# Hybrid attention layer: moving a three-piece tile's last scores behind the projection in the B units, and the v split ahead of the unit's last jobs

### Which function is being tuned?

```python
def fox_attend(q, cq, qpos, k, v, ck, kpos):
    s = jnp.einsum('bqhd,bshd->bhqs', q, k) * (DH_A ** -0.5)
    decay = ...                      # cumulated log forget values
    p = jax.nn.softmax(jnp.where(mask, s + decay, -jnp.inf), axis=-1)
    return jnp.einsum('bhqs,bshd->bqhd', p, v)

def diff_attend(q, qpos, k, v, kpos, lam):
    s = jnp.einsum('bqhmd,bshmd->bhmqs', q, k) * (DH_B ** -0.5)
    s = jnp.where(mask, s - slopes * dist, -jnp.inf)
    p = jax.nn.softmax(s, axis=-1)
    a = p[:, :, 0] - lam * p[:, :, 1]
    return jnp.einsum('bhqs,bshe->bqhe', a, v)

x1 = x + (sigmoid(gate_a) * (oa @ w_oa) + sigmoid(gate_b) * (subln(ob) @ w_ob)) @ w_out
y  = x1 + (silu(a) * b) @ w_down     # [a|b] = causal conv of rms_norm(x1) @ w_up
```

### Which lines change?

Three things change. In B units, the third score piece of tile 8 and its exponentials are now placed behind the job that stands in slot (2, 0) (a third of the v projection, or in the last unit a third of the gate projection), and the combination of tile 8 behind the first scores of tile 4; before, they stood ahead of the job, and the combination ahead of tile 4's scores. The low part of the cached values is no longer put off to the next flush, but done by VectorE where ScalarE does the high part. The split of v (high part on ScalarE, low part on VectorE) is placed ahead of the unit's last jobs, which are a third of a gate projection (G12) and the transposes of the output (OT0 to OT2).

```diff
-    later = {"VS0": [("VB",)], "CS0": [("VCL",)], **({...} if nxt else {})}
+    later = {"VS0": [("VB",)], **({...} if nxt else {})}
...
             plan.append(("C", TILES[n + 1]))
-        if split_tail and kind == "B":
-            act_flush()
-            scores(n + 1, 2)
-            plan.append(("E", TILES[n + 1]))
         flush()
         jobs((n, 0))
-        if split_tail and kind == "A":
+        if split_tail:
             scores(n + 1, 2)
         if kind == "A":
             plan.append(("T", i, 1))
-        if split_tail and kind == "A":
+        if split_tail:
             plan.append(("E", TILES[n + 1]))
-        if kind == "B" and n < 4:
+        if kind == "B" and n < 4 and not split_tail:
             plan.append(("C", TILES[n + 1]))
         act_flush()
         scores(n + 2, 0)
         if kind == "A":
             plan.append(("AV", i, 0))
+        elif split_tail:
+            plan.append(("C", TILES[n + 1]))
         flush()
...
     plan.append(("OFIN",))
-    jobs("end")
     if nxt:
         plan.append(("SPLIT", 2))
+    jobs("end")
...
-                elif it[0] == "VCL":
+                elif it[0] == "VC":
                     dve.wait_ge(S["vch_d"], u + 1)
                     scaled_rest(vc_hl[:, :, 1, :], vc_raw, c_scale, vc_hl[:, :, 0, :])
```

More of the change, by code:

```diff
@@ L81, in unit_plan @@
     then = {"CS0": [("VC",)], **({"KT2": [("H", "FIRST")], "VT2": [("ROOT",)]} if nxt else {})}
-    later = {"VS0": [("VB",)], "CS0": [("VCL",)], **({"V2": [("VA",)], "VT2": [("RD",)], "G02": [("SCALE",)], "KT2": [("L", "FIRST")]} if nxt else {})}
+    later = {"VS0": [("VB",)], **({"V2": [("VA",)], "VT2": [("RD",)], "G02": [("SCALE",)], "KT2": [("L", "FIRST")]} if nxt else {})}
     for a, b in WEIGHTS_AFTER[nxt].items():
```

### What did one profiled run look like?

One profiled execution on the slowest core, in us unless ns is written; L12 is line 12 of the kernel. 1 busy time (PEld: TensorE's weight loads), 2 busy tenths in 40 slices (PEclk: granted clock), 3 DMA queues, 4 the chain that ended last, 5 costly groups with the idle time before them and its releaser, 6 DMA issues.

```text
span 1951.9 us, 32629 instructions
## 1 busy us (share of the span) xinstructions
PE 1828.5 (94%) x11988; PEld 1518.7 (78%) x11988; DVE 1083.9 (56%) x2204; ACT 758.9 (39%) x1329; POOL 109.2 (6%) x183
## 2 busy tenths in 40 slices
PE   5979999999999999998799989999999999999997
PEld 4868888888887878787699986667986669766697
DVE  4535454545456465657655458785247762477621
ACT  3535555554545555565412234442013331133311
POOL 3010100101010101010000000000000000000011
PEclk9979999999999999999799999999999999999999
DMA  6040422414140404033243211111111111111121
GB/s 222 24 135 23 129 72 57 143 46 144 35 121 21 129 21 135 21 113 128 87 135 112 89 55 33 54 43 54 43 35 51 43 49 49 44 43 46 48 84 46
DMA packets 153834, 144.75 MB, mean 74 GB/s; under 512 B 7880, under 2 KB 133938, under 8 KB 153760
## 3 DMA queue, kind: packets, MB, share of 16 engines
q1 hardware_dynamic: 135168, 78.29, 14.3%
q0 software_dynamic: 18592, 65.46, 9.6%
HBM read 112.61 MB, written 31.11 MB: 74 GB/s over the span
## 4 chain that ended last, share of the span: by engine, by line
PE 81%; DVE 7%; ACT 4%; issue 4%; DMA 3%; POOL 0%; DVEq 0%; ACTq 0%; SPq 0%; POOLq 0%
PE bank L718 46%; PE psS L718 18%; PE psO L718 11%; PE psT L906 2%; DMA gate<-gate_scr 2%; ACT pT_h L1085 1%; PE bank L778 1%; DVE sc L1685 1%; DVE m_a L1783 1%; PE psT L718 1%; DVE m_b L1783 1%; ACT sc L1270 0%; PE psT L747 0%; DMA x_tm<-in_x_prompt 0%; PE bank L830 0%
## 5 line engine op out<-in xcount | busy, mean ns | idle before, releaser
L718 PE MATMUL bank<-xn_hi,w_h 128*128 128x364 f32 (+1 forms) x952 | 325.8, 342 | 18.5 <-DVE xn_lo L1478 11.7
L718 PE MATMUL bank<-xn_lo,w_h 128*128 128x364 f32 (+1 forms) x952 | 314.6, 330 | 0.0
L718 PE MATMUL bank<-xn_hi,w_l 128*128 128x364 f32 (+1 forms) x952 | 314.4, 330 | 0.0
L718 PEld LDWEIGHTS bank<-xn_hi,w_h 128*128 128x128 f32 x952 | 180.8, 190 | 32.6 <-issue 23.0
L718 PEld LDWEIGHTS bank<-xn_lo,w_h 128*128 128x128 f32 x952 | 180.9, 190 | 0.0
L718 PEld LDWEIGHTS bank<-xn_hi,w_l 128*128 128x128 f32 x952 | 180.6, 190 | 0.0
L718 PE MATMUL psS<-x_h,wf_l 128*128 128x364 f16 (+1 forms) x528 | 167.5, 317 | 0.0
L718 PE MATMUL psS<-x_h,wf_h 128*128 128x364 f16 (+1 forms) x528 | 167.5, 317 | 0.0
L718 PE MATMUL psS<-x_l,wf_h 128*128 128x364 f16 (+1 forms) x528 | 167.5, 317 | 0.0
L1401 ACT ACTIVATE ct<-u,vecs 128x1090 f32<-128x1090 f32 x44 | 57.1, 1297 | 258.9 <-DVE u L1901 233.4
L1085 ACT ACTIVATE w_h<-wraw 128x1024 fp32r<-128x1024 f32 x81 | 85.1, 1051 | 161.6 <-PE psO L718 161.6
(11 more groups left out here) (356 smaller groups left out, 4102.1 us busy)
## 6 DMA issues: line engine op xcount, KB each, us to landing
wraw<-in_w_up SPq DMA_DIRECT2D x44, 512.0 KB, 3.7
wraw<-in_w_in SPq DMA_DIRECT2D x41, 512.0 KB, 3.7
gate<-gate_scr POOLq DMA_DIRECT2D x16, 544.0 KB, 4.5
wraw<-in_w_down SPq DMA_DIRECT2D x16, 448.0 KB, 3.2
x_scr<-xT POOLq DMA_DIRECT2D x8, 544.0 KB, 5.1
cum_s<-c_scr POOLq DMA_DIRECT2D x8, 544.0 KB, 7.9
sqq<-rt_scr SPq DMA_DIRECT2D x16, 272.0 KB, 4.1
sqk<-rt_scr SPq DMA_DIRECT2D x16, 272.0 KB, 5.1
```

The costliest lines, as they stand in the source:

```text
L718: return pe.matmul(out, w, x, start=first, stop=last, **kw)
```

### How long did it take before?

| | |
|---|---|
| median of 3 runs | 1949.6 us (1948.97 to 1953.56) |
| profiled execution | 1953.56 us, span 1951.9 us |
| PE busy | 1828.5 us (94%) |
| DVE busy | 1083.9 us (56%) |
| ACT busy | 758.9 us (39%) |
| chain that ended last | PE 81%, DVE 7%, ACT 4%, issue 4%, DMA 3% |

### What did the forecast say?

TensorE, busy 94% of the span, was taken as the bound. About 6 us for tile 8's chain in four B units and 1.2 us for the v split gave about +7 us: 1956.6 us, range 1951.5 to 1961.5.

### Faster or slower?

Slower: a run takes 0.68% more time than it did.

| | before | after |
|---|---|---|
| median | 1949.42 us (1948.97 to 1953.56) | 1963.83 us (1959.69 to 1967.45) |
| ratio | | 1.0068, 95% interval 1.0042 to 1.0095 |
| span of the profiled execution | 1951.9 us | 1966.5 us |
| PE busy | 1828.5 us | 1837.4 us |
| mean granted clock | 0.979 | 0.974 |

The kernel became slower by 14 us (0.7%, well outside the noise), twice what the prediction gave, and outside its range. On another chip, beside the kernel before, the same kernel took 1965.37 against 1951.53 us, ratio 1.0078 (1.0064 to 1.0092). The four timed runs of the changed kernel lie apart as their mean granted clock does: 1959.69 us at 0.979, 1961.67 at 0.978, 1965.98 at 0.975 and 1967.45 at 0.973.

What follows compares the result with a forecast made beforehand.

Steps and rivals of the forecast that it cites:

- The chain and the wait behind it: B units, tile 8: serial chain of 5.2 to 5.3 us delays transposes 1.4 us, last unit 1.5 to 1.9; about 6 us.
- the fall of the clock: After idle stretches of TensorE the granted clock had fallen to 0.53 for some microseconds; loss could be more, no size given.
- The v split: Three B units: its 1.15 us ScalarE copy precedes the last gate's evacuation, mostly hidden; 0.4 us each, 1.2 in all.
- The low part of the cached values: Folding it forward moves nothing in A units; no cost was put for it.
- The way to the other side: Three kinds of earlier wait vanish and VectorE's slack absorbs tile 8's new chain, for 1948 us; no separate chance given.

### Why was the prediction wrong?

The main cause of the measured loss of 14 us is the new place of tile 8's last score piece and exponentials in the four B units. It does two things of about the same size. It lays a serial chain open (score piece, minimum, two exponentials, combination), for which TensorE waits 2.1 us; and this wait brings TensorE's granted clock from 1.00 to 0.50 for 6.8 us (three units; 10.2 in the last), in which the next work runs at half speed. With products of no use put into the wait, the chain being as long as in the changed kernel, the clock stayed at 1.00 behind it in the first three of the four units and the time fell from 1965.37 to 1958.91 us on one chip, where the original kernel took 1951.53. So about half the loss, 6.5 us by the medians, is the clock's, and 7.4 us stay, for which the chain accounts (the transposes start 7.2 us late in the traces, over four units). The division is rough, as slow stretches elsewhere differ from execution to execution.

- **The chain and the wait behind it: right.** The prediction built the chain from the rows as 5.2 to 5.3 us and had the transposes start 1.4 us later in a B unit. Between the two traces the step is 1.55, 1.56 and 1.57 us. Two small errors cancel in it: in the third B unit the chain took 5.66 us from the score piece to the transposes, and the projection ahead of it started 1.17 us sooner, not 0.95. In the last unit, given as 1.5 to 1.9 us, the step is 2.54. The four make 7.2 us where the prediction had about 6.
- **The sum left the clock out: wrong, and this is the step that failed.** The prediction named the fall of the clock as something that could come on top and put 0 us for it. It had the row for it: at a unit's end in the trace of before, TensorE idled 1.04 and 0.35 us, and the clock then read 0.50 for 3.4 us, in which products ran slow. The new wait is 2.15 us long and follows shorter ones of 0.53 and 0.24 us. In three B units the slow stretch cost 2.8 to 2.9 us (behind the transposes, the distance by which the trace lies behind that of the original kernel grew by 2.97, 2.88 and 2.83 us with the wait left empty, by 0.04, 0.06 and 0.07 with it filled), nearly twice the 1.55 us by which the transposes came late. It had to be a term of the sum. The row of before gives an estimate of 1.7 us a unit (half of 3.4 us with a busy TensorE), about 7 us in all; its real length, 6.25 busy us at half speed, makes 3.1 us of work to make up, so even that term would have come out small in these units.
- **The clock as cause and not as company: shown.** In the original kernel, order untouched, one more wait at the same place (1.9 us in three units, 0.9 in the last) brought 1964.63 against 1950.24 us. Of two units with the same wait in that kernel's trace, the one with a fall of the clock lost 3.7 us, the one without 2.0. With tile 8's old place but the low part of the cached values done at once, a wait of 2.31 us arose elsewhere, the clock fell behind it as well, and the kernel took 1960.50 us.
- **The v split: mis-sized.** 0.4 us in each of three units had been put for it, 1.2 in all. Moved alone it gave a ratio of 1.0000 (0.9990 to 1.0010), which is too coarse to exclude 1.2 us; its trace shows 0.22 and 0.23 us at the two boundaries that can be compared. Its copy of 1.14 us does stand ahead of the gate's evacuation, which now ends last before the second group of output transposes, but that wait is 0.36 us as against 0.35. With this term too high and the chain's too low, the sum of 7 us comes near the 7.4 us that stay when the clock's part is taken away; that is in part luck.
- **The low part of the cached values: right for the changed kernel, by luck in the B units.** The prediction looked at the A units only. In the changed kernel the flush follows at once, with no work of VectorE between, so VectorE does it in the same place. With tile 8 in its old place it is not neutral: it puts 1.6 us of VectorE (1.28 and 0.35) ahead of the tile's last minimum, and that kernel lost 10 us where the v split alone showed no loss in the times.
- **The way to the other side: refuted.** VectorE's slack did not absorb the chain. In the third B unit the wait of 0.53 us ahead of the score piece is gone, but one of 0.53 us stands ahead of tile 4's first piece instead; the one ahead of its second piece went from 0.85 to 0.24 us, and 2.15 us came ahead of the transposes.
- **A gain that the prediction did not have: not the change's, as far as shown.** At two unit boundaries the slow stretch that the trace of before shows is missing from that of after, worth 1.3 us each. It is not shown to be a gain of the change: the original kernel with nothing but one more wait lacks both stretches too, and the changed kernel with extra products has one of them in one traced execution and none in the other.

The Trainium skill, page "TensorE: Matmul & The Clock Gate", section "Part 1: The HAM clock gate", says that TensorE's clock has two levels, 1.2 and 2.4 GHz, and that activity decides between them. This case's traces agree: the granted clock in a stretch wholly on one side of a change reads 0.50 or 1.00, and starts of 364-column products lie 0.30 us apart at the one and 0.17 at the other.

### What carries over to other kernels?

When a change lays a wait open on a TensorE that was busy without a break, look in the trace of before for what its clock did behind waits of that kind, and put the slow stretch into the sum as a term of its own; here it was about as large as the chain that caused it, and its length differed from place to place (3.4 us behind the waits of the trace of before, 6.8 behind the new ones). Work that hides a chain over ScalarE and VectorE (here one projection of 4 us over two exponentials and a combination) has to be issued behind the chain's first product, not ahead of it. When one part of a change is undone for a test, look whether another part then lands in a new place: the fold of the low part did no harm in the changed order and cost 10 us in the old one. When a median's interval is wider than the term in question, as for the v split, compare the same two points in the traces.

### What did the runs show of the hardware that had not been expected?

- Waits of 1.9 to 2.3 us on a TensorE otherwise busy brought the granted clock to 0.50 in most units. In the changed kernel it stayed there for 6.8 us, through nearly unbroken work (820.2 to 827 us in the third B unit), in the original kernel with one more wait for 3.4 us. The same wait does not always do so: of two B units of that kernel's traced execution, with waits of 1.91 and 1.92 us, the first showed no fall. What decides was not settled.
- Because of this, products that nothing needs can be worth their place: 12 in each of four waits made the changed kernel 6.5 us faster, without the transposes behind them starting any sooner in their unit.
- A table load of ScalarE took 1.28 us each time, two of them around the square root at the end of a B unit. The Trainium skill, page "ScalarE: Activation LUTs", section "What ACT_TABLE_LOAD costs", gives 1283 ns for the load itself, and the trace agrees.
